# Scaling the normed rows on ScalarE, and the second block's transposes inside the first up product

### Which function is being tuned?

```python
x = x + gate_a * (y @ w_out[l])

h = rms_norm(x, g_norm_ffn[l]) * (1.0 + scale_f) + shift_f
g, u = jnp.split(h @ w_gate_up[l], 2, axis=-1)
x = x + gate_f * ((jax.nn.silu(g) * u) @ w_down[l])
return rms_norm(x, g_final)
```

### Which lines change?

The scaling of the normed rows by the reciprocal root moves from VectorE to ScalarE, behind the root. The transposes of the second block move from ahead of the second gate product into the first up product, behind the fifth of its eight tiles.

```diff
@@ TensorE @@
                     n = GATE0 + 2 * j + kind
-                    if j == 0 and kind == 0 and i:
-                        x_transposes(i)
                     low_done(pe, n)
...
                         last = split_product(nc, bank[m % NBANK][:, 0:w], t_hi[:, t, i * P:(i + 1) * P],
                                              t_lo[:, t, i * P:(i + 1) * P], hi[:, t, :], lo[:, t, :], t == 0, t == DT - 1)
+                        if m == 1 and t == DT // 2:
+                            x_transposes(1)
                     last.then_inc(S_["ffn"], 1)
@@ ScalarE, norm(i) @@
                     nc.scalar.activation(root[:, i:i + 1], ssq[:, i:i + 1], ACT.Sqrt, bias=k.eps[:, 0:1], scale=1.0 / D)\
                        .then_inc(S_["x_root"], 1)
+                    act.wait_ge(S_["x_inv"], i + 1)
+                    nc.scalar.activation(xn[:, i, :], x1[:, i, :], ACT.Copy, scale=inv[:, i:i + 1]).then_inc(S_["xn"], 1)
@@ VectorE @@
                     nc.vector.reciprocal(inv[:, i:i + 1], root[:, i:i + 1]).then_inc(S_["x_inv"], 1)
-                    dve.wait_ge(S_["x_inv"], i + 1)
-                    nc.vector.tensor_scalar(xn[:, i, :], x1[:, i, :], inv[:, i:i + 1], None, ALU.mult).then_inc(S_["xn"], 1)
                     es = range(TX + i * GROUPS, TX + (i + 1) * GROUPS)
```

### What does the profiler show before the change?

How to read it: one execution, slowest core, us unless ns; L and a number is a source line. 1 busy time by engine, 2 the same in 40 slices (tenths; PEclk the granted TensorE clock), 3 DMA queues, 4 the chain that set the end, 5 groups by cost and what they waited for, 6 DMA issues and landing times. The chain is left out here.

```text
span 675.9 us, 10122 instructions; the slowest of 8 cores (665.8 to 675.9 us)
## 1 busy us (share of the span) xinstructions
PE 592.5 (88%) x3717; PEld 535.3 (79%) x3717; DVE 402.8 (60%) x839; ACT 322.6 (48%) x602; POOL 238.7 (35%) x173
## 2 busy tenths in 40 slices
PE   2448887997898999999997999797899999999995
PEld 1448786987787897988996888576899999997884
DVE  0874667652683468865766446758536666565334
ACT  4027684872872466646445325544444444353311
POOL 3006344356983875657485444307000000000000
PEclk9758887999897998999998999688899999999999
DMA  8988854739497295634453064077555765449201
GB/s 255 332 264 256 272 201 164 233 74 318 136 308 212 63 278 164 217 109 151 149 182 129 33 188 172 0 234 264 187 187 188 247 219 187 156 187 324 80 1 62
DMA packets 46694, 124.79 MB, mean 185 GB/s; under 512 B 3710, under 2 KB 23606, under 8 KB 45494
## 3 DMA queue, kind: packets, MB, share of 16 engines
q1 hardware_dynamic: 46646, 124.15, 56.8%
HBM read 123.02 MB, written 1.11 MB: 184 GB/s over the span
## 5 line engine op out<-in xcount | busy, mean ns | idle before, releaser
L646 POOL TENSOR_TENSOR w_lo<-w_raw,w_hi 128x512 fp32r<-128x512 f32 (+1 forms) x84 | 114.2, 1386 | 183.8 <-ACT w_hi L924 183.7
L1769 DVE TENSOR_TENSOR o_lo<-o_raw,o_hi 128x3072 fp32r<-128x3072 f32 (+2 forms) x22 | 67.4, 3064 | 35.6 <-ACT o_hi L1673 35.6
L85 PE MATMUL o_bank<-o_hi,in_t_hi 128*128 128x384 f32 (+1 forms) x256 | 85.0, 332 | 3.3 <-DVE in_t_lo L1814 3.3
L85 PE MATMUL p_acc<-h_halves,w_hi 128*128 128x256 f32 (+1 forms) x232 | 83.4, 360 | 3.3 <-POOL w_lo L646 2.8
L87 PE MATMUL o_bank<-o_hi,in_t_lo 128*128 128x384 f32 (+1 forms) x256 | 83.2, 325 | 0.0
L86 PE MATMUL o_bank<-o_lo,in_t_hi 128*128 128x384 f32 (+1 forms) x256 | 83.1, 324 | 0.0
L85 PE MATMUL p_acc<-w_hi,h_halves 128*128 128x264 f32 (+2 forms) x272 | 80.2, 295 | 0.7 <-DVE y L1244 0.6
L86 PE MATMUL p_acc<-h_halves,w_hi 128*128 128x256 f32 (+1 forms) x232 | 79.3, 342 | 0.0
L87 PE MATMUL p_acc<-h_halves,w_lo 128*128 128x256 f32 (+1 forms) x232 | 78.9, 340 | 0.0
L86 PE MATMUL p_acc<-w_lo,h_halves 128*128 128x264 f32 (+2 forms) x272 | 77.2, 284 | 0.0
L87 PE MATMUL p_acc<-w_hi,h_halves 128*128 128x264 f32 (+2 forms) x272 | 77.0, 283 | 0.0
(11 more groups left out here) (205 smaller groups left out, 1322.8 us busy)
## 6 DMA issues: line engine op xcount, KB each, us to landing
o_raw<-in_w_gate_up SPq DMA_DIRECT2D x12, 1536.0 KB, 7.9
w_raw<-in_w_pan SPq DMA_DIRECT2D x34, 512.0 KB, 6.0
bias<-nf_rows SPq DMA_DIRECT2D x24, 512.0 KB, 7.4
tokens<-in_w_ada SPq DMA_DIRECT2D x24, 512.0 KB, 7.5
o_raw<-in_w_down SPq DMA_DIRECT2D x7, 1536.0 KB, 8.4
x_half<-in_x_half SPq DMA_DIRECT2D x9, 1024.0 KB, 9.2
ada<-in_w_ada SPq DMA_DIRECT2D x16, 512.0 KB, 14.2
tokens<-in_x_tok SPq DMA_DIRECT2D x16, 512.0 KB, 10.2
```

What stands on the lines that cost most here:

```text
L85: nc.tensor.matmul(out, a_hi, b_hi, start=first, stop=False)
L646: last = nc.gpsimd.tensor_tensor(w_lo[:, slot, rows, 0:w], raw_part(n)[:, rows, :], f32(w_hi[:, slot, rows, 0:w]), ALU.subtract)
L1769: nc.vector.tensor_sub(lo, whole, f32(hi)).then_inc(w_lo, 1)
```

### What were the times without the change?

| | before |
|---|---|
| median of three runs | 676.27 us |
| span of the profiled execution, slowest core | 675.9 us |
| spans of the eight cores | 665.8 to 675.9 us |
| TensorE matmuls busy | 592.5 us (88%) |
| VectorE busy | 402.8 us (60%) |
| ScalarE busy | 322.6 us (48%) |
| GpSimd busy | 238.7 us (35%) |

### What was predicted before the run?

The prediction took TensorE to be bounded, where the change acts, by the chain feeding it. The second gate product starting 3.35 us sooner reaches the end, with the 1.8 us clock cost unchanged: 672.8 us, range 670.6 to 675.2.

### What happened to the run time?

The edit saved 0.72% of the run time.

| | before | after |
|---|---|---|
| median, 8 runs each | 676.4 us | 671.88 us |
| ratio, with its 95% interval | | 0.9928 (0.9904 to 0.9951) |
| span of the profiled execution, slowest core | 675.9 us | 670.8 us |
| VectorE busy | 402.8 us | 397.5 us |
| ScalarE busy | 322.6 us | 324.3 us |

The kernel is 0.72% faster, 4.9 us by the ratio (3.3 to 6.5 us).

The account below looks back on a forecast made before the run.

Parts of the forecast that it names:

- The first scaling lasts until GpSimd is done, and ScalarE does it sooner: First block: scaling falls from 5.73 us on VectorE to about 1.06 us on ScalarE; first gate product starts 3.9 us sooner.
- GpSimd's second subtraction keeps part of this back: Ahead of the first up product: TensorE waits about 2.2 us for GpSimd's second subtraction, starting that product near 473.8.
- The transposes inside the up product shorten the second gap to 1.9 us: Ahead of the second gate product: transposes after five of eight tiles, near 476.4, shrink the 2.99 us gap to 1.9 us.
- I take the cost as unchanged: Low clock behind the second block's gap cost about 1.8 us; a shorter gap and a new one leave that unchanged.
- The second gate product 3.35 us sooner, and the end with it: Second gate product starts near 480.3 instead of 483.65; TensorE is busy without a gap behind it, so the end gains this.
- The way to slower, low clock through a whole product behind each of two gaps: Both shorter gaps bring low clock through a whole product each, 7.2 us against 1.8 us: 678.3 us; slower had chance 0.06.

### Why was the prediction right, and where a step was not?

The prediction was 672.8 us (670.6 to 675.2); measured were 671.88 us, 4.9 us less than before by the ratio (3.3 to 6.5 us). The cause is that TensorE waits less ahead of the FFN's first four products (gate and up of the first block of rows, then gate and up of the second), and both parts of the change take some of that waiting. GpSimd makes the low parts of the first gate panel and then of the first up panel by two subtractions; the traces are counted from the start of the first, on cores where the second follows at once. From there to the product behind the second block's gate product it was 29.7 to 29.8 us on three of six such cores before, the slowest among them, and 28.2 to 31.5 us on the others. With the scaling moved alone it was 27.7 us, with the transposes moved alone 26.6 to 26.7 us on four of five cores (28.4 us on the fifth), with both 24.6 us, or 26.1 us on the two slowest cores of the profile. From there to the end both kernels need the same 186.4 us, so what is gained there is gained at the end.

- The first scaling lasts until GpSimd is done, and ScalarE does it sooner: right. It took 5.73 us on VectorE and 1.15 us on ScalarE (1.06 was forecast), and TensorE's idle time ahead of the first transposes, up to 3.61 us, is gone. That GpSimd is what it waited for was only read from two ends that nearly coincide. Two things show it. The plain scaling ended 7.3 to 7.4 us behind GpSimd's start on all eight cores of before, though it started 1.6 to 5.0 us behind it. And with the scaling left on VectorE, in a form that also writes a sum, it took 1.28 us in the middle of GpSimd's subtraction, and TensorE's products started as with the scaling on ScalarE.
- GpSimd's second subtraction keeps part of this back: right, with the start of the up product mis-sized by half a microsecond. The wait for it was forecast as 2.2 us; it is 2.26 us on the slowest core and 0.2 to 1.8 us on the others. The up product was forecast 14.1 us behind GpSimd's start and starts at 13.6 us, against 15.7 to 15.8 us on most cores before. Some 0.2 us of the forecast was added behind GpSimd's end; the rest is that the two subtractions end sooner, at 13.5 to 13.6 us instead of 13.9 to 14.0 us, with no plain VectorE scaling beside them. With the second subtraction in two halves the wait vanished, and the second gate product started 18.7 to 19.3 us behind GpSimd's start instead of 20.4 to 21.9 us.
- The transposes inside the up product shorten the second gap to 1.9 us: right in kind, wrong in the sum. It is 1.40 to 1.42 us, from 2.99 us. Three of eight tiles, nine matmuls of 0.174 us or 1.57 us, now stand in the gap, and 2.99 less 1.57 is 1.42 us. From the transposes to the gate product it stayed 4.0 us (3.9 was forecast).
- "I take the cost as unchanged", of the low clock: this step failed as a statement on the kernel. Its size was 1.6 us on the slowest core before (5.84 us for the second gate product, against 4.24 us at full clock), near the 1.8 us forecast. Behind the shorter gap the clock does not fall any more: the second gate product took 5.8 to 6.9 us on six of eight cores before, and 4.2 to 4.3 us on all eight after. On the two slowest cores the cost came back in another place: behind a wait for GpSimd of 2.26 us the up product's first five tiles took 4.27 us, and behind one of 1.77 us 4.09 us, instead of 2.72 us.
- The second gate product 3.35 us sooner, and the end with it: on the slowest core that product started only 2.1 us sooner, as the up product ran at the lower clock, and the other 1.6 us came from its own full clock. That the two add up to 3.7 us, near the forecast, is partly luck: on two cores where the wait for GpSimd was 0.3 and 0.9 us both gains were kept, and it is 5.2 us.
- The way to slower, low clock through a whole product behind each of two gaps, did not come: one gap brought it in part, on two of eight cores, and the other on none.

The remaining difference between 3.7 us and the 5.1 us by which the two profiled spans differ lies ahead of the change: GpSimd started 1.4 us sooner in the execution of after, before the first instruction that the change moves. It is no effect of what was changed. How much of the 4.9 us between the medians is of this kind no run shows; their interval holds both 3.7 and 5.2 us.

### What carries over to other kernels?

If an elementwise operation of VectorE takes many times its usual duration and ends just behind an instruction of GpSimd, move it to ScalarE or write it in a form that GpSimd does not hold up; both gave 2.1 us here. Then look at once for the next wait behind it: with the scaling moved alone the first gate product started 3.9 to 4.4 us sooner, and the wait for GpSimd's second subtraction left 2.1 us of it. Matmuls that need not wait, put into a gap of TensorE, can pay twice: with the transposes moved alone 1.6 us by their own length, and 1.6 us by the clock that no longer fell.

### What did the runs show of the hardware?

- A scaling of 128x1024 numbers on VectorE took 0.75 us alone, and 1.55 to 5.78 us while GpSimd subtracted (2.39 to 5.73 us in the kernel before), always until just behind the end of GpSimd's instruction: on core 7 of the kernel before GpSimd's first subtraction ended at 458.05 us and the scaling at 458.62 us.

```profile
456.23 2.39 DVE L1822 TENSOR_SCALAR y<-x,o_inv 128x1024 f32<-128x1024 f32 x1
...
451.21 6.84 POOL L1758 TENSOR_TENSOR o_lo<-o_raw,o_hi 128x3072 fp32r<-128x3072 f32 x1 [26.45 <-ACT o_hi L1673]
```

- The form with a sum took 1.28 us and a read of 0.08 us, whether GpSimd subtracted or not: slower than the plain form alone, and faster than it beside GpSimd. The Trainium skill, page SBUF — State Buffer, section Who interferes with whom, says that of a VectorE instruction in a mode with two ports and one of GpSimd, whoever issues first gets the shared ports for the whole instruction and the other "fully blocks". The Trainium skill says in the same section that a tensor_scalar can be in such a mode, but not the form that also writes out its accumulator. The traces agree in both points: beside GpSimd's first subtraction the plain form was held to its end on all sixteen cores, and the form with a sum took its 1.28 us on all eight.
- Ahead of the up product TensorE's granted clock fell behind idle times of 1.77 to 2.26 us on four cores (two after the change, two with the scaling moved alone), and did not fall behind 1.14 to 1.66 us on five others. Ahead of the second gate product it did not fall behind 1.39 to 1.42 us on any of the sixteen cores of the changed kernel and of the transposes moved alone. Behind 2.98 to 2.99 us it fell on six of eight cores before, and on four of eight in each of the two kernels with only the scaling changed; so at that length the idle time alone did not decide it. The levels show in the matmuls' spacing, 0.32 us at 1.2 GHz (a window inside such a stretch, on core 0 before, has a granted clock of 0.52) and 0.174 us at 2.4 GHz.
